# Forty-eight conditioning chunks moved to the second block, beside four panel places and a rotary exchange by transfer

## The chip, the cores and the metric

The kernel runs on one core of a Trainium2 chip. The metric is device time in microseconds (us), the median of several executions. The engines are named as the profile names them: PE (TensorE, with PEld for its weight loads), DVE (VectorE), ACT (ScalarE), POOL (GpSimd) and SP (SyncE, which only issues transfers here).

## What is computed

Two transformer blocks in a row on 256 tokens of width 2048, all in float32. The first block has two layers of two attentions side by side (GQA with rotary turns on q and k, and MLA), for 256 context and 256 latent tokens. The second block is a forgetting attention beside a gated recurrence (LRU), and then a PEER layer: the scores of 8 heads over product keys choose 16 experts of 16,384 per head and token. Every layer's input is modulated by a conditioning vector that goes through a large matrix of its own:

```python
def first_block(...):
    for l in range(DEPTH):                                  # 2 layers
        shift, scale, gate = jnp.split(sc @ w_ada[l] + b_ada[l], 3, axis=-1)
        h_lat = rms_norm(x, norm_g[l]) * (1.0 + scale[:, None]) + shift[:, None]
        lat_a, lat_b = mixer_inputs(h_lat, w_in[l], ...)    # 37 panels, q and k normed and turned
        ...
        x = x + gate[:, None] * merge_groups(o_a, lat_a[3], o_b, lat_b[3], w_out[l])
def second_block(...):
        mod = sc @ w_ada[l] + b_ada[l]
        sh1, sc1, ga1, sh2, sc2, ga2 = jnp.split(mod, N_ADA, axis=-1)
        h = _rmsnorm(x, g_mix[l]) * (1.0 + sc1[:, None, :]) + sh1[:, None, :]
        x = x + ga1[:, None, :] * _hybrid_mixer(h, w_in[l], ...)
        h = _rmsnorm(x, g_ffn[l]) * (1.0 + sc2[:, None, :]) + sh2[:, None, :]
        x = x + ga2[:, None, :] * _peer(h, peer_w_q[l], peer_k1[l], peer_k2[l], peer_u[l], peer_v[l])
def apply_rope(x, tables):
    x1, x2 = jnp.split(x, 2, axis=-1)
    return jnp.concatenate([x1 * cos - x2 * sin, x2 * cos + x1 * sin], axis=-1)
```

## The kernel before

**Panels.** Every projection's weights stream from HBM as panels of 1 MB (128 partitions by 2048 floats), each of which gives one tile of 128 outputs. SP issues their loads into a ring of places (`ring_at`, `slot_of`): three in the first block, six in the second. A load is issued when the panel that held its place has been split (`load_next`). A panel is split in two halves: ACT rounds a half to w_hi (L1625) and DVE subtracts to get w_lo (L1632). PE then makes three products for each piece (hi by hi, lo by hi, hi by lo; L1310), 48 matmuls a panel, 512 wide while context tokens are in the tile and 256 wide for latent tokens alone. There are four places for split halves, so DVE and ACT can be two panels ahead of PE.

**Stages.** From the span's start: first layer's input projection (37 panels) 118 to 505 us, GQA attention to 575, up-projection (7 panels) to 655, MLA attention to 740, output projection (16) to 922; second layer's input projection 945 to 1205, GQA to 1250, up-projection to 1320, MLA to 1372, output projection to 1465; second block's mixing stage (42 panels: f, lx, then q, k, v and LRU of 8 heads, ly) 1490 to 1776, its output projection (16) 1776 to 1876, the query projection of the PEER layer (16) 1890 to 1980, the keys' matmuls (L1319) and the choice of experts, then 128 panels of all experts (the dense stage, while the first tokens' rows are gathered) from 2000 to 2696, and the rest of the PEER layer to the end.

**Conditioning chunks.** The product with w_ada is not made on PE. Its 192 columns of 1 MB are 32 early ones and 160 chunks that are woven into the projections. POOL loads chunk n into one of two places (L1044) once chunk n - 2 has been used, and DVE multiplies it by the vector and sums along the row (`ada_chunk`: L2166, a read of the sum, and an addition of the bias L2169). The first 48 chunks do this twice, for context and latent. Where DVE does a chunk is a table: `ada_after` says how many come after each panel, filled by `spread` (a number of chunks over weights per panel). All 160 are made in the first block, and the second block's first panel load waits for the last of them.

**Rotary turn.** After the norm of a q or k group, PE swaps its two halves by a matmul with a permutation (L1148, at the panel `swap_at`), and DVE makes the turn with three operations a panel later (`dve_turns`, L2310 to L2312). In the up-projection four swaps are on PE (L1187), and their turns are `rotate` (L2327). PE's sum of squares of a group is L1140.

**Other names.** L1517 is a matmul of the attention's softmax, L2395 the normalising ahead of it; L1319 the small matmuls after a conv (L2456, DVE) in the mixing stage and those of the keys; L1374 the first matmul after a head's normalising (L2504) in the mixing stage; L2263 DVE's copy of a result out of PSUM, here of the transposed queries. `gate_d` is a column of the conditioning result that is written to HBM and read back as a row.

Of the kernel before, what the change touches and what calls it, by code (L numbers as in the profile page):

```python
# [26 lines left out]
P = 128  # L27
# [59 lines left out]
N_ADA = sum(ADA)  # L87

# [29 lines left out]
def build(nc, panels, ada, xin, cvec, cols_d, consts_d, bada_d, bf_d, peer_u, peer_v, gfin_d, out):  # L118
    plan = make_plan()
    ctx = ExitStack()  # L120
    with ctx:
# [41 lines left out]
        ring_at = [RING, RING + PANEL, ADAR, ADAR + PANEL, CACT, CACT + PANEL]  # L163
        dense_at = [RING, RING + PANEL, AR + 6144, CACT + D]
# [3 lines left out]
        slot_of = [None] * COND + [i % SLOTS if i < first_2 else (i - first_2 + SLOTS) % len(ring_at) for i in range(COND, first_u)]  # L168
# [99 lines left out]
        roped = sem("roped")  # L268
        s_ready = sem("s_ready")
# [44 lines left out]
        totals = dict(out=0, V=0, A=0, N=0, sq=0, ms=0, swap=0, unit=0, head=0, xn=0, ada=0, xh=0, xl=0, md=0, half=0, gate=0)  # L314
# [79 lines left out]
        def inside(st, groups, panels_of):  # L394
# [6 lines left out]
            for gr, made in zip(groups, panels_of):  # L401
# [10 lines left out]
                if "rope" in gr:  # L412
                    gr["swap_at"] = swap_at = max(ready_at, swap_at) + 1
                    gr["rope_at"] = swap_at + 1
                    totals["swap"] += 1

# [28 lines left out]
        for j, n in enumerate([2] * 5 + [1] * 12 + [2] * 4 + [1] * 16):  # L445
            ada_after[COND + 60 + j] = n
        spread(COND + 97, 9, [1] * 6 + [0])
        spread(COND + 104, N_ADA - 2 * DC - 147, [1] * 13 + [0] * 3)

        g = COND  # L450
        X = region(AR, DC, T2)
        for layer in range(DEPTH):
# [41 lines left out]
            if layer == 0:  # L494
                begun["next"], st["quad"], st["ahead"] = st, QUAD, 2 * QUAD
            g += 37
# [57 lines left out]
            st["ropes"] = [dict(rope=qr[:, i, S:T2], pair=1, sw=totals["swap"] + i, of=st["outs"][i]) for i in range(4)]  # L554
            totals["swap"] += 4
            g += 7
# [3 lines left out]
            if layer == 0:  # L560
                stage("load_c2", engines=("sp",))
# [20 lines left out]
            if layer == 0:  # L582
                summed["post"] = "c2"
# [8 lines left out]
            stage("store_x", x=X, gate=layer == DEPTH - 1, engines=("sp",))  # L592
# [97 lines left out]
        keys["choose"], keys["upto"] = 0, queries["k"]  # L690
        g += 1
# [108 lines left out]

        def half_freed(eng, m):
# [11 lines left out]
        def _(sp):  # L813
# [14 lines left out]
            def load_next(i):  # L828

                holder = holder_of[i]  # L830
                if holder is None or holder < COND + QUAD <= first_2 <= i:
                    if i >= first_2:
                        sp.wait_ge(ada_used, N_ADA - 2 * DC)
# [10 lines left out]
            for st in stages:  # L844
# [22 lines left out]
                elif st["kind"] == "store_x":  # L867
# [3 lines left out]
                    if st["gate"]:  # L871
                        a = ADA0[2] + 5 * DC
                        with nc.allow_non_contiguous_dma(reason="one column of the gates becomes a row"):
                            sp.dma_start(gate2_d.rearrange("o (c p) -> p (o c)", p=P),
                                         mod[:, a:a + DC, LAT:LAT + 1].rearrange("p a b -> p (a b)")).then_inc(gate2_out, 16)
# [39 lines left out]
                elif st["kind"] == "gemm":  # L915
                    gs = [o["g"] for o in st["outs"] if o["g"] is not None]
                    ahead = len(ring_at) if max(gs, default=0) + 1 >= first_2 else SLOTS
# [80 lines left out]
        def _(pool):  # L998
# [38 lines left out]
            for n in range(N_ADA - 2 * DC):  # L1037
                o = first_chunk.get(n - 2)
# [90 lines left out]
        def pe_inside(pe, st, step):  # L1129

            for gr in st["inside"]:
# [9 lines left out]
                if gr.get("swap_at") == step:  # L1141
                    if gr["sw"]:
                        pe.wait_ge(roped, gr["sw"])
                    if gr.get("stat", True):
                        pe.wait_ge(normed, gr["ms"] + 1)
                    else:
                        pe.wait_ge(evac[gr["made"][0]["eng"]], gr["made"][0]["ev"] + 1)
# [1739 lines left out]
```

## Time and profile before

| | before |
|---|---|
| median of 3 executions | 3216.72 us (3214.74 to 3217.26) |
| the profiled execution | 3216.67 us, its span 3214.9 us |
| mean granted clock of PE | 0.962 of full |
| busy: PE, DVE, ACT, POOL | 2915.2 (91%), 2459.4 (77%), 1230.5 (38%), 714.9 us (22%) |
| moved | 934.87 MB, 291 GB/s in the mean |

The times are those of whole executions on the chip; the span goes from the first to the last instruction of the one that was profiled. Busy shares are means over stages with different limits.

### The profile page before, as it was taken

What the parts mean: (1) busy time and instruction counts of PE and PEld (TensorE: products, weight loads), DVE (VectorE), ACT (ScalarE), POOL (GpSimd) and SP (SyncE); (2) the same over time, 40 slices, a digit from 0 to 9 for tenths busy, and PEclk for the clock granted to TensorE, in tenths of its full rate; (3) what the DMA queues carried; (4) which work ended last, traced back from release to release, by engine and by line L of the source; (5) the groups of instructions that cost most, each with busy time, mean ns of one, the idle gap of its engine ahead of it and who ended that gap; (6) DMA issues with size and microseconds to landing.
All of it is one profiled execution on the core that took longest, in us unless ns stands there. A gap on an engine that the chain in (4) does not pass through costs nothing.

```text
span 3214.9 us, 39706 instructions
## 1 busy us (share of the span) xinstructions
PE 2915.2 (91%) x15118; PEld 2329.1 (72%) x15118; DVE 2459.4 (77%) x3409; ACT 1230.5 (38%) x1885; POOL 714.9 (22%) x744
## 2 busy tenths in 40 slices
PE   7999999899999998999999999999999996756663
PEld 3677787777879997798999999888888885222221
DVE  2489996757878887588644655898989996988886
ACT  3332224444244345445535454444444442111111
POOL 0001100001310100051000000222222225777773
PEclk9999999999999999999999999999999998888877
DMA  9655673536859794377444544999999999999997
GB/s 392 262 209 195 253 287 128 197 118 249 314 217 339 285 369 170 150 283 268 155 148 145 184 171 159 415 413 416 403 417 405 414 396 367 390 409 409 409 410 311
DMA packets 164173, 934.87 MB, mean 291 GB/s; under 512 B 23824, under 2 KB 44560, under 8 KB 56720
## 3 DMA queue, kind: packets, MB, share of 16 engines
q0 software_dynamic: 75264, 503.46, 39.9%
q1 hardware_dynamic: 74896, 405.80, 32.4%
q10 hardware_dynamic: 13824, 23.07, 1.9%
q8 instruction: 121, 1.98, 0.2%
q14 instruction: 68, 0.56, 0.0%
HBM read 902.89 MB, written 29.37 MB: 290 GB/s over the span
## 4 chain that ended last, share of the span: by engine, by line
PE 65%; DVE 16%; DMA 8%; issue 4%; POOL 4%; ACT 2%; DVEq 0%; ACTq 0%; POOLq 0%; SPq 0%
PE psum L1310 32%; PE psum L1209 17%; DMA memh<-dots,memr 4%; DVE psum L2690 3%; DVE w_lo L1632 3%; PE psum L1507 3%; DVE junk L2166 2%; PE psum L1526 2%; PE psum L1260 2%; POOL memr L1077 2%; POOL memh L1065 1%; PE psum L1274 1%; DMA memr<-in_peer_v_dram,memr 1%; PE psum L1241 1%; PE psum L1448 1%
## 5 line engine op out<-in xcount | busy, mean ns | idle before, releaser
L1632 DVE TENSOR_TENSOR w_lo<-memr,w_hi 128x1024 fp32r<-128x1024 f32 x642 | 782.0, 1242 | 309.6 <-ACT w_hi L1625 309.0
L1625 ACT ACTIVATE w_hi<-memr 128x1024 fp32r<-128x1024 f32 x642 | 671.8, 1057 | 869.6 <-PE psum L1310 331.1
L1310 PE MATMUL psum<-h_hi,w_hi 128*128 128x512 f32 (+1 forms) x1600 | 558.0, 349 | 7.7 <-DVE w_lo L1632 7.2
L1310 PE MATMUL psum<-h_hi,w_lo 128*128 128x512 f32 (+1 forms) x1600 | 547.9, 342 | 0.0
L1310 PE MATMUL psum<-h_lo,w_hi 128*128 128x512 f32 (+1 forms) x1600 | 547.8, 342 | 0.0
L2166 DVE CUSTOM_DVE_ANT_0 junk<-memr 128x2048 bf16<-128x2048 f32 x208 | 486.9, 2341 | 38.0 <-DMA memr<-in_ada_dram 36.0
L1209 PE MATMUL psum<-w_hi,l_hi 128*128 128x512 f32 x1024 | 399.1, 390 | 3.9 <-DVE w_lo L1632 3.1
L1209 PE MATMUL psum<-w_hi,l_lo 128*128 128x512 f32 x1024 | 398.4, 389 | 0.0
L1209 PE MATMUL psum<-w_lo,l_hi 128*128 128x512 f32 x1024 | 398.4, 389 | 0.0
L1553 PE MATMUL psum<-memr,memh 128*128 128x512 f32 x448 | 246.0, 708 | 147.0 <-ACT memh L2085 118.3
L1044 POOL DMA_DIRECT2D memr<-in_ada_dram x160 | 86.6, 542 | 1188.8 <-DVE mod L2169 1060.6
L1310 PEld LDWEIGHTS psum<-h_hi,w_hi 128*128 128x128 f32 x1600 | 303.2, 189 | 48.1 <-DVE w_lo L1632 7.5
L1310 PEld LDWEIGHTS psum<-h_lo,w_hi 128*128 128x128 f32 x1600 | 303.2, 190 | 38.0 <-issue 3.4
L1310 PEld LDWEIGHTS psum<-h_hi,w_lo 128*128 128x128 f32 x1600 | 303.2, 189 | 35.2
L1553 PEld LDWEIGHTS psum<-memr,memh 128*128 128x128 f32 x448 | 98.9, 229 | 293.3 <-ACT memh L2085 146.6
L1310 PE MATMUL psum<-l_hi,w_hi 128*128 128x256 f32 x848 | 242.8, 286 | 0.0
L2690 DVE SCALAR_TENSOR_TENSOR psum<-memr,memh,psum 128x2048 f32<-128x2048 f32 x98 | 230.7, 2354 | 13.0 <-DMA memr<-in_peer_v_dram,memr 5.6
L1310 PE MATMUL psum<-l_hi,w_lo 128*128 128x256 f32 x848 | 239.9, 283 | 0.0
L1310 PE MATMUL psum<-l_lo,w_hi 128*128 128x256 f32 x848 | 239.9, 283 | 0.0
L1209 PEld LDWEIGHTS psum<-w_hi,l_hi 128*128 128x128 f32 x1024 | 192.2, 188 | 45.7 <-DVE w_lo L1632 4.9
L1209 PEld LDWEIGHTS psum<-w_lo,l_hi 128*128 128x128 f32 x1024 | 192.2, 188 | 40.1
L1209 PEld LDWEIGHTS psum<-w_hi,l_lo 128*128 128x128 f32 x1024 | 192.2, 188 | 39.6
(335 smaller groups left out, 4684.2 us busy)
## 6 DMA issues: line engine op xcount, KB each, us to landing
memr<-in_panels_dram SPq DMA_DIRECT2D x341, 1024.0 KB, 7.5
memr<-in_ada_dram POOLq DMA_DIRECT2D x160, 1024.0 KB, 5.2
dots<-sq ACTq DMA_DIRECT2D x64, 256.0 KB, 9.8
memh<-in_panels_dram SPq DMA_DIRECT2D x10, 1024.0 KB, 13.5
memr<-in_xin_dram SPq DMA_DIRECT2D x4, 1024.0 KB, 8.6
memr<-in_panels_dram SPq DMA_DIRECT2D x8, 512.0 KB, 16.1
gstore<-sq ACTq DMA_DIRECT2D x16, 256.0 KB, 2.8
memh<-gstore SPq DMA_DIRECT2D x2, 2048.0 KB, 8.0
```

What stands on the lines that cost most here:

```text
L1044: pool.dma_start(adar[:, n % 2, :], ada[n]).then_inc(ada_in[n % 2], 16)
L1077: pool.indirect_dma_start(out=row_views[r % NSLOT], out_offset=None, in_=peer_v[:, :], in_offset=bass.IndirectOffsetOnAxis(ap=idx[:, EARLY ...
L1209: ins = pe.matmul(bank(2 * (group % 2) + t), x_[:, kc, t * P:t * P + P], u_[:, c, :], start=kc == 0 and j == 0, stop=kc == DC - 1 and j == 2)
L1260: ins = pe.matmul(bank(o["bank"])[:, 0:o["w"]], w_[:, at, :], x_[:, c, :], start=c == 0 and j == 0, stop=c == RC - 1 and j == 2)
L1310: ins = pe.matmul(bank(o["bank"])[:, 0:o["w"]], w_[:, c, :], x_[:, kc, :], start=kc == 0 and j == 0, stop=kc == DC - 1 and j == 2)
L1507: ins = pe.matmul(b[:, 0:nk], lt, rh, start=j == 0, stop=j == len(u["s"]) - 1)
L1526: ins = pe.matmul(bank(O_BANK + u["hn"] % 2)[:, u["col"]:u["col"] + P], u["v"][c], probT[:, u["n"] % 2, c * P:c * P + P], start=c == 0, st ...
L1553: ins = pe.matmul(bank(b), diags[:, q % DIAGS, :], row_views[r % NSLOT][:, 512 * b:512 * b + 512], start=first and i == 0, stop=m in (HEAD ...
L1625: act.activation(hi, a, ACT.Copy).then_inc(hi_ready, 1)
L1632: dve.tensor_tensor(lo_, a, hi.bitcast(F32), ALU.subtract).then_inc(lo_ready, 1)
L2166: chain(dve.tensor_tensor_reduce(junk[:, :], w, cact[:, v_, :], 1.0, 0.0, ALU.mult, ALU.add, mod[:, a, m:m + 1]))
L2690: dve.scalar_tensor_tensor(sums_dve, row, by, sums_dve, ALU.mult, ALU.add).then_inc(row_added, 1)
```

## The change

There are five parts.

1. Of the 160 chunks 112 stay in the first block (`ADA_FIRST`) and 48 are made in the second: 24 in the mixing stage by a list of zeros and ones, 8 in its output projection, and 16 in the query projection, one per panel. In the first block the input projections have 42 and 32 instead of 46 and 46, the up-projections 3 and 4 instead of 14 and 9 (none at the first three panels), the output projections 19 and 13 instead of 32 and 13.
2. The late chunks have one place (`ada_place`), and POOL issues the load of chunk n when chunk n - 1 has been used (`lag`). DVE writes the product over the chunk, where before it wrote to a scratch tile of bf16.
3. The second block's panels have four places instead of six (`SECOND`).
4. The 20 single rotary groups of q and k are no longer swapped on PE. ACT issues two transfers from SBUF to SBUF, each of half a tile (64 partitions by 256 floats), into one of two buffers; DVE turns them two panels after instead of one. The pairs of the up-projection keep PE's swap.
5. The second block's conditioning vector is loaded after the first layer's store, and its silu made in the second input projection; the store of `gate_d` comes after the keys' panel load and waits for all chunks.

The core of the diff:

```diff
+ADA_FIRST = N_ADA - 2 * DC - 3 * DC
...
+        SECOND = (5, 0, 3, 1)
...
-        slot_of = [None] * COND + [i % SLOTS if i < first_2 else (i - first_2 + SLOTS) % len(ring_at) for i in range(COND, first_u)]
+        slot_of = [None] * COND + [i % SLOTS if i < first_2 else SECOND[(i - first_2) % len(SECOND)] for i in range(COND, first_u)]
...
-                    gr["rope_at"] = swap_at + 1
+                    gr["rope_at"] = swap_at + (1 if gr["pair"] else 2)
...
-        spread(COND, 46, [0] * 5 + [1.1] * 12 + [1.4] * 18 + [0] * 2)
-        spread(COND + 37, 14, [1] * 6 + [0])
-        spread(COND + 44, 32, [1] * 14 + [0] * 2)
...
+        spread(COND, 42, [0] * 5 + [1.2] * 12 + [1.35] * 18 + [0] * 2)
+        spread(COND + 37, 3, [0] * 3 + [1] * 3 + [0])
+        spread(COND + 44, 19, [1] * 14 + [0] * 2)
...
+        for j, n in enumerate([0] + [1, 0] * 4 + [0, 1, 0, 1] + [0, 1, 0] + [1, 1, 0] * 6 + [1] * 5 + [0] * 3):
+            ada_after[first_2 + j] = n
+        spread(first_2 + 42, 8, [1] * 14 + [0] * 2)
+        spread(first_2 + 58, 16, [1] * 16)
...
+        def ada_place(n):
+
+            return (n % 2, n // 2) if n < ADA_FIRST else (0, ADA_FIRST // 2 + n - ADA_FIRST)
...
-                o = first_chunk.get(n - 2)
+                lag = 2 if n < ADA_FIRST else 1
+                o = first_chunk.get(n - lag)
...
-                    pool.wait_ge(ada_used, n - 1)
-                pool.dma_start(adar[:, n % 2, :], ada[n]).then_inc(ada_in[n % 2], 16)
+                    pool.wait_ge(ada_used, n - lag + 1)
+                slot, _ = ada_place(n)
+                pool.dma_start(adar[:, slot, :], ada[n]).then_inc(ada_in[slot], 16)
...
+                if gr.get("swap_at") == step and not gr["pair"]:
+                    act.wait_ge(normed, gr["ms"] + 1)
+                    if gr["moves"] >= 2:
+                        act.wait_ge(roped, moved_before[gr["moves"]])
+                    for a, b in ((0, HD // 2), (HD // 2, 0)):
+                        act.dma_start(exchanged[gr["moves"] % 2][a:a + HD // 2, :],
+                                      gr["rope"][b:b + HD // 2, :]).then_inc(exchange_in[gr["moves"] % 2], 16)
...
-                chain(dve.tensor_tensor_reduce(junk[:, :], w, cact[:, v_, :], 1.0, 0.0, ALU.mult, ALU.add,
+                chain(dve.tensor_tensor_reduce(junk[:, :] if n < ADA_FIRST else w, w, cact[:, v_, :], 1.0, 0.0, ALU.mult, ALU.add,
```

On DVE, at the end of the query projection, the order before is a row of splits and then the two copies of the transposed queries (L2263):

```order
L2337 TENSOR_TENSOR l_lo<-memr,l_hi 128x256 x5
L1632 TENSOR_TENSOR w_lo<-memr,w_hi 128x1024 x31
L2263 COPY memr<-psum 128x512 x2
L2611 COPY memr<-consts 128x1
L2612 COPY memr<-memh 128x256
```

After the change (L1649 is the split, L2191 and L2194 the chunk, L2288 the copy):

```order
L1649 TENSOR_TENSOR w_lo<-memr,w_hi 128x1024 x2
L2191 ISA memr,mod<-memr 128x2048
L2191 ISA mod 128x1
L2194 TENSOR_SCALAR mod<-mod,bada 128x1
L1649 TENSOR_TENSOR w_lo<-memr,w_hi 128x1024 x2
L2191 ISA memr,mod<-memr 128x2048
L2191 ISA mod 128x1
L2194 TENSOR_SCALAR mod<-mod,bada 128x1
L2288 COPY memr<-psum 128x512 x2
L2641 COPY memr<-consts 128x1
```

Between each panel's two splits and the next panel's there is now a chunk, 16 times, and the last one stands ahead of the copies.

On PE, in the second layer's input projection, this stands before between two panels of which the first is followed by a group's swap and the next group's sum of squares:

```order
L1310 MATMUL psum<-h_lo,w_hi 128x256
L1310 MATMUL psum<-h_hi,w_lo 128x256
L1148 MATMUL psum<-memr,consts 128x256 [waits normed,roped]
L1140 MATMUL psum<-sq,ones 128x256 [waits sq_ready,rinv_ready]
L1310 MATMUL psum<-h_hi,w_hi 128x256 [waits lo_ready,evac_act]
```

And after, at the same place:

```order
L1323 MATMUL psum<-h_lo,w_hi 128x256
L1323 MATMUL psum<-h_hi,w_lo 128x256
L1158 MATMUL psum<-sq,ones 128x256 [waits sq_ready,rinv_ready]
L1323 MATMUL psum<-h_hi,w_hi 128x256 [waits lo_ready,evac_act]
```

The swap with its two waits is gone from PE; the sum of squares and its waits are the same.

## Rows read from the trace of the kernel before

**Rows 1.** Windows: length, then busy us of PE, PEld, DVE, ACT, POOL; PEclk, DMA share, GB/s.

```profile
616.80:623.80 7.00, 5.03 (x12) 3.98 (x13) 6.90 (x12) 0.00 (x0) 0.56 (x2) 0.51 0.76 300
945.00:1205.00 260.00, 257.91 (x1764) 240.22 (x1763) 221.20 (x270) 106.56 (x147) 31.99 (x50) 1.00 0.88 329
1272.20:1279.00 6.80, 6.05 (x26) 5.88 (x27) 6.70 (x11) 1.33 (x2) 0.53 (x1) 0.50 0.79 306
...
1890.00:1980.00 90.00, 89.64 (x749) 89.43 (x748) 42.20 (x42) 40.70 (x55) 0.00 (x0) 1.00 0.44 164
2000.00:2696.00 696.00, 690.15 (x3040) 570.22 (x3040) 628.84 (x668) 307.22 (x336) 157.73 (x135) 1.00 0.99 406
```

**Rows 2.** Chain of waits, query projection's end: start, us, what.

```profile
1897.14 80.64 PE psum L1310 x672
...
1979.89 7.40 PE psum L1319 x64
```

**Rows 3.** What PE waited for, 118 to 1490 us: total, times, longest.

```profile
PE psum L1517 <- DVE sq L2395: 10.8, 14, 2.6
PE psum L1187 <- DVE memr L2327: 8.6, 2, 4.4
PE psum L1310 <- DVE w_lo L1632: 7.2, 5, 3.1
PE psum L1260 <- DVEq L2760: 4.3, 2, 2.3
PE psum L1148 <- DVE memr L2312: 3.0, 3, 2.1
PE psum L1241 <- DVE h_lo L2337: 2.5, 3, 1.3
```

**Rows 4.** Timeline, DVE and POOL, one chunk: start, us, instruction [idle before].

```profile
992.27 2.28 DVE L2166 CUSTOM_DVE_ANT_0 junk<-memr 128x2048 bf16<-128x2048 f32 x1
...
994.59 0.21 DVE L2169 TENSOR_SCALAR mod<-mod,bada 128x1 f32<-128x1 f32 x1
...
995.10 0.53 POOL L1044 DMA_DIRECT2D memr<-in_ada_dram  x1 [10.51 <-DVE mod L2169]
```

**Rows 5.** The chunk loads, whole span, then last output projection.

```profile
DMA to landing us min/median/max: 4.9/5.2/13.5
...
DMA to landing us min/median/max: 5.0/6.9/8.3
```

**Rows 6.** Timeline, PE, a swap and the sum behind it.

```profile
1036.12 0.59 PE L1148 MATMUL psum<-memr,consts 128*128 128x256 f32 x2
1036.55 0.59 PE L1140 MATMUL psum<-sq,ones 128*128 128x256 f32 x2
```

**Rows 7.** DMA issues, second input projection: count, KB each, median us to landing.

```profile
gstore<-sq ACTq DMA_DIRECT2D x15, 128.0 KB, 6.9
```

**Rows 8.** Timeline, DVE and PE, start of the second GQA attention.

```profile
1207.65 2.29 DVE L2166 CUSTOM_DVE_ANT_0 junk<-memr 128x2048 bf16<-128x2048 f32 x1 [2.63 <-DMA memr<-in_ada_dram]
...
1212.90 0.63 PE L1517 MATMUL psum<-consts,sq 128*128 128x128 f32 x4 [2.56 <-DVE sq L2395]
```

**Rows 9.** Timeline, mixing stage: an lx panel on PE, then a head, DVE and PE.

```profile
1544.61 1.35 PE L1319 MATMUL psum<-memr 128*128 128x256 f32 x5 [1.48 <-DVE memr L2456]
...
1709.15 1.22 DVE L1632 TENSOR_TENSOR w_lo<-memr,w_hi 128x1024 fp32r<-128x1024 f32 x1 [0.83 <-ACT w_hi L1625]
1711.34 1.23 DVE L1632 TENSOR_TENSOR w_lo<-memr,w_hi 128x1024 fp32r<-128x1024 f32 x1 [0.97 <-ACT w_hi L1625]
...
1712.67 0.35 DVE L2504 TENSOR_SCALAR sq<-sq,stat 128x256 f32<-128x256 f32 x1
...
1713.08 0.44 PE L1374 MATMUL psum<-consts,sq 128*128 128x128 f32 x2
```

**Rows 10.** Timeline, DVE, start and end of the query projection.

```profile
1894.42 1.23 DVE L1632 TENSOR_TENSOR w_lo<-memr,w_hi 128x1024 fp32r<-128x1024 f32 x1 [1.32 <-ACT w_hi L1625]
...
1978.25 0.69 DVE L2263 COPY memr<-psum 128x512 f32<-128x512 f32 x1 [0.94 <-PE psum L1290]
```

More of the change, by code:

```diff
@@ L268, in build @@
         roped = sem("roped")
+        exchange_in = [sem(f"exchange_in{i}") for i in range(2)]
         s_ready = sem("s_ready")
@@ L313, in build @@
         stages = []
-        totals = dict(out=0, V=0, A=0, N=0, sq=0, ms=0, swap=0, unit=0, head=0, xn=0, ada=0, xh=0, xl=0, md=0, half=0, gate=0)
+        totals = dict(out=0, V=0, A=0, N=0, sq=0, ms=0, swap=0, turned=0, moved=0, unit=0, head=0, xn=0, ada=0, xh=0, xl=0, md=0, half=0, gate=0)
         split_out = []
@@ L413, in inside @@
                     gr["swap_at"] = swap_at = max(ready_at, swap_at) + 1
-                    gr["rope_at"] = swap_at + 1
+                    gr["rope_at"] = swap_at + (1 if gr["pair"] else 2)
                     totals["swap"] += 1
+                    gr["moves"] = totals["turned" if gr["pair"] else "moved"]
+                    totals["turned" if gr["pair"] else "moved"] += 1
         def add(st, made):
@@ L495, in build @@
                 begun["next"], st["quad"], st["ahead"] = st, QUAD, 2 * QUAD
+            if layer == 1:
+                st["post"] = "c2"
             g += 37
@@ L553, in build @@
             st["sides"] = kr
-            st["ropes"] = [dict(rope=qr[:, i, S:T2], pair=1, sw=totals["swap"] + i, of=st["outs"][i]) for i in range(4)]
+            st["ropes"] = [dict(rope=qr[:, i, S:T2], pair=1, sw=totals["swap"] + i, moves=totals["turned"] + i, of=st["outs"][i])
+                           for i in range(4)]
             totals["swap"] += 4
+            totals["turned"] += 4
             g += 7
@@ L591, in build @@
                     o["gained"] = ("final_g", out_chunk(o["n"] - summed["outs"][0]["n"]))
-            stage("store_x", x=X, gate=layer == DEPTH - 1, engines=("sp",))
+            stage("store_x", x=X, engines=("sp",))
+            if layer == 0:
+                stage("load_c2", engines=("sp",))
         X = X[:, :, S:T2]
@@ L690, in build @@
         keys["choose"], keys["upto"] = 0, queries["k"]
+        stage("store_gate", engines=("sp",))
         g += 1
@@ L870, in _ @@
                     nout += 1
[L871 to L875, printed above, removed]
+                elif st["kind"] == "store_gate":
+                    sp.wait_ge(ada_used, N_ADA - 2 * DC)
+                    a = ADA0[2] + 5 * DC
+                    with nc.allow_non_contiguous_dma(reason="one column of the gates becomes a row"):
+                        sp.dma_start(gate2_d.rearrange("o (c p) -> p (o c)", p=P),
+                                     mod[:, a:a + DC, LAT:LAT + 1].rearrange("p a b -> p (a b)")).then_inc(gate2_out, 16)
                 elif st["kind"] == "load_gain":
@@ L916, in _ @@
                     gs = [o["g"] for o in st["outs"] if o["g"] is not None]
-                    ahead = len(ring_at) if max(gs, default=0) + 1 >= first_2 else SLOTS
+                    ahead = len(SECOND) if max(gs, default=0) + 1 >= first_2 else SLOTS
                     upto = min(max(gs) + 1 + ahead, first_u + SLOTS) if gs else nxt
@@ L1140, in pe_inside @@
                     pe.matmul(bank(SUM_BANK)[:, 0:w], ones[:, :], sq[:, n % 2, 0:w], start=True, stop=True).then_inc(sq_used, 1)
[L1141 to L1147, printed above, removed]
-                    pe.matmul(bank(SWAP_BANK)[:, 0:S], con("swap2" if gr["pair"] else "swap", P), gr["rope"],
+                if gr.get("swap_at") == step and gr["pair"]:
+                    pe.wait_ge(evac[gr["made"][0]["eng"]], gr["made"][0]["ev"] + 1)
+                    pe.matmul(bank(SWAP_BANK)[:, 0:S], con("swap2", P), gr["rope"],
                               start=True, stop=True).then_inc(swapped, 1)
@@ L1569, in build @@
         fm = sb("fm", [P, S])
+        exchanged = [fm[:, :], region(AR + 8704, RC, T2)[:, RC - 1, 0:S]]
+        moved_before = {}
+        for gr in (gr for s_ in stages for gr in s_.get("inside", ()) if "rope" in gr and not gr["pair"]):
+            moved_before[gr["moves"] + 2] = gr["sw"] + 1
         def raw_panel(g):
@@ L1664, in taken @@
                     act.preload_act_table_set("natural_log_exp_and_others")
-                if st.get("post") == "c2" and p_ == 1:
+                if st.get("post") == "c2" and p_ == 2:
                     act.wait_ge(c2_in, 16)
@@ L2571, in taken @@
                     dve_gated(dve, p_ - LY0 - 1)
+                for j in range(o["ada"]):
+                    ada_chunk(dve, o["ada0"] + j, chain)
                 if p_ == LY0 + 6:
```

26 lines of the change are left out of this document (13 added, 13 removed).

## The prediction, made before the changed kernel was run

> **What bounds the kernel now.** I read the table of windows first. In every stage that the change touches TensorE (PE) is busy nearly throughout: 257.91 of 260 us in the second layer's input projection, 89.64 of 90 in the query projection; in the dense stage both PE (690.15 of 696) and the DMA engines (0.99) are full [rows 1]. So a matmul saved on PE, or a wait of PE removed, shortens the time one for one, and the dense stage can't give anything back: it starts when the keys are through. The chain of waits at the query projection's end says the same: 672 matmuls of L1310 in one piece of 80.64 us, then transposes and copies, then the 64 key matmuls of 7.40 us [rows 2]. 672 are 14 panels of 48, so a panel of 256-wide matmuls takes 80.64 / 14 = 5.76 us, 0.12 a matmul. The list of what PE waited for gives the places in the first block where it stands: in all 10.8, 8.6, 7.2, 4.3, 3.0 and 2.5 us, all for DVE [rows 3].
>
> **What a chunk costs.** On DVE it takes 2.5 us, from the read's start at 992.27 to the addition's end at 994.59 + 0.21 = 994.80; POOL issues the next load 0.30 us later, at 995.10 [rows 4]. A load needs 4.9 us at least and 5.2 in the median from issue to landing, and in the last output projection 6.9 in the median [rows 5]; I take 5.1 where one load is under way at a time. Before, two loads are under way at once and none of this shows: of 160 chunks few wait.
>
> **Gains, first block.**
> - Rotary swaps. A swap of L1148 starts at 1036.12, what follows it at 1036.55: 0.43 us of PE [rows 6]. 20 go: 8.6 us. With them go PE's waits for the turn (L1148, 3.0 us in 3) [rows 3]. What takes their place is hidden: two DMA issues on ACT, which is busy 106.56 of 260 us there [rows 1]; the transfers (64 KB each, half a tile) are nearest to the gate stores of 128 KB from the same queue, 6.9 us to landing [rows 7], and the turn now comes two panels after, over 11 us. If the cover went, DVE would stand and PE behind it (second rival).
> - Up-projections. L1187 waits 8.6 us in 2 for the turn of L2327 [rows 3], since DVE is behind with chunks put at the first panels. The new list has none at panels 0 to 2: 8.6 us. After each wait PE ran at half the granted clock: 0.51 and 0.50 in the 7 us behind, with 5.03 and 6.05 us busy [rows 1]; work that takes 5.03 there takes half at full clock, so (5.03 + 6.05) / 2 = 5.5 us come back. Together 14.1.
> - A chunk of the second input projection waited 2.63 us for its landing and held the softmax behind it, PE 2.56 [rows 8]. Fewer chunks there: 2.0. The out-projection's chunks, 45 to 31 over both layers, free L1310's waits for w_lo in part: of 7.2 I take 1.5.
> Sum 8.6 + 3.0 + 14.1 + 2.0 + 1.5 = 29.2.
>
> **Losses, second block.** Per panel of 5.76 us DVE has two splits of 1.23 us, so a chunk of 2.5 fits in time; what counts is what stands behind it in DVE's order.
> - Mixing stage, 24 chunks. At the lx panels the convolution is already late for PE (1.48 us at L1319 [rows 9]); a chunk ahead of it costs its 2.5 once, with the next 3 in all. In heads 1 and 2 DVE also has the recurrence: 2.5 each. In heads 3 to 7 the normalising of L2504 (from 1712.67) ends as L1374 starts on PE (1713.08); a chunk before the two splits eats their idle times of 0.83 and 0.97 and leaves 2.5 - 1.8 = 0.7 late [rows 9], five times 3.5. With 0.5 for the ly panels 3 + 5 + 3.5 + 0.5 = 12. The bounds: nothing but the first 3, and 24 x 2.5 = 60 if none had cover; the rows at the heads put it near 12, and I take 3 to 20.
> - Output projection, 8 chunks in 14 panels: 0.5.
> - Query projection, 16 chunks, one per panel. The late chunks have one place, and the load of chunk n waits until chunk n - 1 has been used. So the chain is addition, POOL, load, read: 0.30 + 5.1 + 2.5 = 7.9 us a chunk, against PE's 5.76 us a panel. DVE splits a panel, then waits for that panel's chunk, and only then splits the next; PE gets a panel each 7.9 us. DMA isn't the limit (share 0.44 there [rows 1]; two MB in 7.9 us). The first panel's split ends at 1894.42 + 1.23 = 1895.65 [rows 10], the first chunk at 1898.1, the sixteenth at 1898.1 + 15 x 7.9 = 2016.6; 2 more for panel and gain loads that collide at the start: 2018.6. Behind it stand DVE's copies of the transposed queries, which opened the keys at 1978.25 [rows 10]. So + 40.4.
> - The keys. PE has then idled some 10 us. After idle times of 4 us the clock fell to half for 7 us [rows 1], and so the keys' 7.40 us [rows 2] lose about 3.
> Sum 12 + 0.5 + 40.4 + 3 = 55.9.
>
> In the load's price the Trainium skill differs a little. "DMA: Bandwidth & Descriptors", in its part on the two components of a transfer's cost, has about 2.0 us fixed plus the bytes at the full rate of all engines, which for 1 MB comes to 4.4 us (an estimate from that page). No load in this trace is that quick (4.9 at least [rows 5]), and by the page the query projection would lose about 30 us and the total be near 3233.
>
> Nothing else weighs: the gate's store is moved behind the keys, and with it one collision of panel loads; four panel places keep loads about two panels ahead, when one panel's split frees the place that is loaded, over 11 us before its use against 4.9 for a load.
>
> The profiled execution took 3216.67 us, the median of the three times is 3216.72, so the sum needs no shift: 3216.67 - 29.2 + 55.9 = 3243.4, in round figures 3243.5.
>
> **The rivals.**
> 1. The forecast: one-place chain at 7.9 us a panel. 0.60.
> 2. Its loads land as in the last output projection, 6.9 instead of 5.1: 15 x 1.8 = 27 more, 3271. For it: here too a panel load is issued just ahead. Against it: the DMA share there is far higher. 0.13.
> 3. The exchange does not pay: DVE becomes the bound in the second input projection. A q panel's period falls from 6.62 (5.76 + two times 0.43) to 6.19 us, while DVE has 2 x 1.23 + 2.5 and about four operations of 0.4: 6.5. Over 16 panels that is 5 us behind, which the four split halves mostly absorb, and the stage's mean stands against it (221.20 of 260 busy, with 14 chunks or 35 us to go [rows 1]). If it holds, or the transfers come late, the 11.6 is lost: 3255. 0.08.
> 4. The clock. A pause of 2.1 us in each 7.9 in the query projection lets the granted clock fall for the whole stage. The rows show a fall after pauses over 4 us, and a return while PE worked [rows 1, 3]; for pauses of 2 us there is no row. At 1.2 GHz a panel takes 11.5 us, 16 take 184 instead of 118: 3310. 0.04. The Trainium skill's page "TensorE: Matmul & The Clock Gate" has the clock depend on sustained activity, which speaks for this case; the trace agrees only for the longer pauses.
> 5. Not slower: DVE's relief reaches every wait of PE on DVE in the first block. The six of [rows 3] add to 36.4; 15.1 of them is counted already (3.0 + 8.6 + 2.0 + 1.5), so 21.3 more: 3222. The same end is reached from the other side when the chain in the query projection closes at 6.5 us a panel, a landing of 3.7, which no row shows. It decides from 20.3 us more gain than I count (3223). For it: all these waits name DVE. Against it: most are in attention, where DVE's own work, not a chunk, is what PE waits for. 0.12.
> 6. The change is not what it says: the order of instructions shows both the missing swap and the chunk between the splits, so only a size can differ. 0.03, on either side.
>
> **How the numbers follow.** A difference under 0.2% (6.4 us) is about what a measurement of this kernel can't tell from no change. The likeliest case gives 3243.5. The range leaves out rival 4 and the outer half of rival 5, and at the top takes in rival 2: 3224 to 3272. The mixing stage's bounds (3 to 20 for 12) and the page's 30 for 40 lie inside. Slower: nearly all of case 1 (0.58), 0.13, 0.08, 0.04, 0.01 of the fifth and 0.02 of the sixth: 0.86. Same: 0.02 + 0.06 + 0.01 = 0.09. Faster: 0.05 of the fifth.
>
> **What the changed profile would show.** No swap row in the input projections; PE in the second one busy some 10 us less, and its next stage 12 us or so earlier. No wait of several us at the up-projections' pair matmuls, and a clock of 1.00 behind them. In the query projection 16 chunk reads about 7.9 us apart, each waiting for its own load for about 2.5 us; PE waiting some 2 us a panel for w_lo; the stage over 30 us longer. Keys on half clock. The dense stage unchanged in length. I am wrong if those reads stand 6 us apart (the load is quicker than any seen), if the split of a panel isn't held by the chunk before it, or if PE's clock in the stage is near 0.5.

## The result, and the profile after

| | before | changed |
|---|---|---|
| median | 3215.73 us (4 runs, 3209.65 to 3217.26) | 3251.63 us (4 runs, 3248.28 to 3260.44) |
| ratio | | 1.0119 (95% interval 1.0095 to 1.0144) |
| span of the profiled execution | 3214.9 us | 3246.5 us |
| busy: PE, DVE | 2915.2, 2459.4 us | 2912.4, 2457.8 us |

The changed kernel is 1.2% slower, about 38 us by the ratio. The engines do the same work; what is new is idle time of PE. To find where, I set the 642 splits of panel halves on DVE (L1632 before, L1649 after) side by side: the same split does the same work in every kernel here, so the distance of two chosen splits is the length of a stage. The table gives the length before, and the difference to it for each profiled execution of this study (us; the runs are told below).

```
stage                  opening  in0    up0    out0   in1    up1    out1   mix    out2   query  keys   dense  rest
before                 129.5    458.1  163.8  199.7  310.3  117.8  118.7  302.6  93.9   75.9   30.9   680.9  532.8
changed                -4.8     -3.0   -7.8   -0.1   -10.9  -6.3   +1.4   +13.8  -0.9   +44.8  +6.0   +0.4   -1.0
e_exchange_only        -3.1     +7.3   -0.7   +0.0   -0.1   -0.2   +0.5   +0.2   +1.3   -0.0   -0.0   -0.7   -0.7
e_alternate            -3.3     -2.9   -7.8   -0.1   -8.5   -6.1   +14.5  +12.1  -0.9   +5.3   -1.4   -0.2   -0.7
e_two_places           -1.7     -2.4   -6.8   -0.1   -11.4  -7.0   +4.1   +18.4  +0.6   +10.7  +5.3   -0.4   +1.0
e_dense_swap           +3.0     -3.1   -7.7   -0.0   -10.9  -7.0   +0.9   +14.8  +0.6   +36.7  +9.0   -0.5   -0.2
f_root_first           -3.2     -0.5   +0.3   -0.1   -2.4   -0.3   +3.1   +0.0   +0.0   -0.0   -0.0   +0.6   +0.0
f_no_exchange          -3.9     -4.2   -8.6   +0.2   -8.1   -7.0   -0.5   +17.1  +0.6   +45.1  +6.3   +0.6   -0.5
f_best_pe              -2.3     -4.4   -8.4   -0.1   -1.9   -7.0   +0.5   +29.2  +3.1   +9.3   -1.0   +0.2   +0.8
f_best_ex              -3.1     -9.8   -7.8   -0.1   -9.2   -7.0   +1.1   +32.5  +4.1   +9.6   -1.1   -0.5   -0.1
g_changed_root_first   -3.2     -9.8   -7.8   +0.0   -12.1  -6.1   -1.1   +13.8  -0.9   +43.8  +6.0   +0.2   +1.0
g_best                 -1.4     -8.8   -7.8   +0.1   -7.0   -7.0   +0.8   +13.8  +0.6   +0.7   +0.0   +0.9   -0.3
```

The stages are bounded by splits 8, 78, 92, 124, 198, 212, 246, 330, 358, 386, 392 and 640 (counted from 0). A bound lies some panels inside its stage, at the split that goes through when PE has begun there, so "in" holds the input projection with the GQA attention behind it, and "up" the up-projection with the MLA attention. The opening moves by several us from run to run, in kernels whose opening is the same, and is left out of all sums below. Within a stage runs that do the same there agree to 1 or 2 us, at times 3, so smaller differences carry nothing.

Of the changed kernel, first the windows (length, busy us of PE, PEld, DVE, ACT, POOL; PEclk, DMA share, GB/s) that answer to [rows 1]: the second layer's input projection, the query projection and its end, the keys, the dense stage.

```profile
924.00:1184.00 260.00, 259.84 (x1772) 241.38 (x1771) 195.77 (x240) 116.98 (x160) 26.78 (x38) 1.00 0.78 286
1900.00:1984.00 84.00, 69.11 (x519) 67.07 (x519) 50.07 (x52) 23.93 (x31) 5.80 (x11) 0.94 0.65 249
1984.00:2008.00 24.00, 8.62 (x64) 7.54 (x62) 12.05 (x14) 4.69 (x7) 1.06 (x2) 0.78 0.46 181
2008.80:2018.90 10.10, 10.07 (x64) 9.91 (x64) 3.91 (x19) 4.82 (x13) 0.00 (x0) 0.72 0.86 31
2033.00:2729.00 696.00, 689.96 (x3039) 569.93 (x3037) 629.06 (x667) 306.50 (x335) 158.75 (x136) 1.00 1.00 406
```

PE is busy 69.11 of 84 us where it was busy 89.64 of 90, and the DMA engines are at 0.65, so neither is the bound. The 64 key matmuls take 10.07 us at a granted clock of 0.72 (0.50 until 2014.4 us, 1.00 behind), where [rows 2] had 7.40. The dense stage is as it was.

The chain of waits in the query projection (start, us, what), two rounds of it:

```profile
1892.40 5.02 DMA memr<-in_ada_dram
...
1897.44 2.29 DVE memr L2191
...
1899.77 0.22 DVE mod L2194
1900.00 0.28 issue
1900.28 4.93 DMA memr<-in_ada_dram
...
1905.24 2.29 DVE memr L2191
...
1907.58 0.23 DVE mod L2194
1907.80 0.28 issue
1908.09 5.05 DMA memr<-in_ada_dram
```

From load to load it is 1900.28 - 1892.40 = 7.88 and 1908.09 - 1900.28 = 7.81 us: load, read, addition, issue, and no panel's work in it. The loads' time to landing in that stretch, and what DVE's reads there waited for (us, times) and what PE waited for from 1880 to 2025:

```profile
DMA to landing us min/median/max: 4.9/5.0/5.5
```

```profile
DMA memr<-in_ada_dram: 48.5, 14
```

```profile
PE psum L1323 <- DVE w_lo L1649: 23.0, 12, 6.1
PE psum L1332 <- DVE memr L2288: 8.4, 1, 8.4
```

PE waits 1.9 us in the mean for a split that stands behind a chunk on DVE, 12 times. L1332 is the keys' matmul, and DVE's copy ahead of it stands behind the last chunk.

The end of the stage holds something that the forecast did not have. DVE, then SP, then ACT:

```profile
1987.50 1.21 DVE L1649 TENSOR_TENSOR w_lo<-memr,w_hi 128x1024 fp32r<-128x1024 f32 x1
1996.49 1.23 DVE L1649 TENSOR_TENSOR w_lo<-memr,w_hi 128x1024 fp32r<-128x1024 f32 x1 [7.77 <-ACT w_hi L1642]
1997.63 2.28 DVE L2191 CUSTOM_DVE_ANT_0 memr<-memr 128x2048 f32<-128x2048 f32 x1
...
2005.47 2.29 DVE L2191 CUSTOM_DVE_ANT_0 memr<-memr 128x2048 f32<-128x2048 f32 x1 [3.04 <-DMA memr<-in_ada_dram]
...
2007.94 1.28 DVE L2288 COPY memr<-psum 128x512 f32<-128x512 f32 x2
```

```profile
1988.74 0.80 SPq L835 DMA_DIRECT2D memr<-in_panels_dram  x2
```

```profile
1995.40 1.06 ACT L1642 ACTIVATE w_hi<-memr 128x1024 fp32r<-128x1024 f32 x1 [16.45 <-DMA memr<-in_panels_dram]
```

The split at 1987.50 is the last of the query panels, and the one at 1996.49 is the first of the dense stage. Its panel goes to the first ring place, which by `SECOND` held the very last query panel; so its load is issued when that is split (1988.74), and the last two chunks stand on DVE behind the split that waits for it. The load of the chunk that is read at 1997.63 was issued at 1987.88, and no load of that stretch took over 5.5 us, so it had landed by 1993.4. Before the change, with six places, that load was issued at 1951.63 and the split made at 1970.33, 19 us later.

In the mixing stage PE waits for the normalising of a head (total, times, longest), before and after:

```profile
PE psum L1374 <- DVE sq L2504: 0.7, 2, 0.4
```

```profile
PE psum L1387 <- DVE sq L2532: 8.7, 8, 2.9
```

All its waits in that stage add to 8.0 us before and 17.7 after, 9.7 more. The granted clock fell to 0.50 once in the stage before (at 1774 us, behind the norm) and three times after (at 1516, 1584 and 1755 us, the first two behind waits of 2.5 and 2.9 us). By the length of these falls, with PE busy throughout, the two more of them cost an estimated 3.4 us. Together that is 13.1 of the 13.8.

### The profile page after: what moved, and what is told of

It is laid out like the page before. It is cut to its first block, busy times and chain, and to the rows that moved or that the text cites. A ratio compares the mean times of both kernels' runs of the same rounds, so it can differ in the third digit from the quotient of the medians.

```text
span 3246.5 us, 39663 instructions
## 1 busy us (share of the span) xinstructions
PE 2912.4 (90%) x15078; PEld 2330.4 (72%) x15078; DVE 2457.8 (76%) x3409; ACT 1230.9 (38%) x1885; POOL 722.6 (22%) x744
## 4 chain that ended last, share of the span: by engine, by line
PE 62%; DVE 18%; DMA 11%; issue 4%; POOL 3%; ACT 2%; DVEq 0%; ACTq 0%; POOLq 0%; SPq 0%
PE psum L1323 28%; PE psum L1222 17%; DMA memh<-dots,memr 4%; DVE w_lo L1649 4%; DVE psum L2720 3%; PE psum L1273 3%; PE psum L1520 3%; DMA memr<-in_ada_dram 3%; PE psum L1539 2%; DVE memr L2191 2%; DMA memr<-in_panels_dram 2%; POOL memr L1095 2%; POOL memh L1083 1%; PE psum L1287 1%; DMA memr<-in_peer_v_dram,memr 1%
## 5 line engine op out<-in xcount | busy, mean ns | idle before, releaser
L1649 DVE TENSOR_TENSOR w_lo<-memr,w_hi 128x1024 fp32r<-128x1024 f32 x642 | 783.9, 1247 | 263.4 <-ACT w_hi L1642 262.3
L2191 DVE CUSTOM_DVE_ANT_0 junk<-memr 128x2048 bf16<-128x2048 f32 x160 | 373.0, 2332 | 13.5 <-DMA memr<-in_ada_dram 11.8
L2720 DVE SCALAR_TENSOR_TENSOR psum<-memr,memh,psum 128x2048 f32<-128x2048 f32 x98 | 230.8, 2355 | 13.1 <-DMA memr<-in_peer_v_dram,memr 5.5
```

What stands on the lines that cost most here:

```text
L1649: dve.tensor_tensor(lo_, a, hi.bitcast(F32), ALU.subtract).then_inc(lo_ready, 1)
L2191: chain(dve.tensor_tensor_reduce(junk[:, :] if n < ADA_FIRST else w, w, cact[:, v_, :], 1.0, 0.0, ALU.mult, ALU.add, mod[:, a, m:m + 1]))
L2720: dve.scalar_tensor_tensor(sums_dve, row, by, sums_dve, ALU.mult, ALU.add).then_inc(row_added, 1)
```

## The experiments

Each label's time is its median beside the kernel before on the same chip (3215.7 us in the first set, 3217.2 in the second, 3216.7 in the third).

**The exchange alone.** The kernel before with part 4 of the change and nothing else.

> The kernel before with the rotary exchange by transfers alone; all chunks and places as before. The sum of the prediction: 20 swaps of 0.43 us and PE's 3.0 us of waits for the turn go, so 11.6 us faster than before, near 3204. The rival (the vector engine becomes the bound in the second input projection, or the transfers come late): no gain, near 3216, with waits of PE for w_lo in that stage that take the place of the swaps.

Measured: 3222.74 us, ratio 1.0029 (1.0018 to 1.0040), 0.3% slower, and so slower than the theory and the rival both had it. The 20 swaps are gone and the time went up, +7.3 us in the first layer's input projection and nothing gained elsewhere. What PE waited for from 118 to 500 us there:

```profile
PE psum L1145 <- ACT psum L1662: 6.4, 2, 4.0
PE psum L1310 <- DVE w_lo L1636: 5.8, 3, 5.0
```

The first row is new: PE's sum of squares waits for ACT's root of the group before. The changed kernel has it too (4.7 us in 2), and its timeline tells why (DVE, then ACT, then PE):

```profile
206.16 0.43 DVE L2340 TENSOR_TENSOR memr<-memr,fm 128x256 f32<-128x256 f32 x1
```

```profile
206.67 1.12 ACTq L1667 DMA_DIRECT2D fm<-memr  x2
207.89 0.66 ACT L1674 ACTIVATE psum<-psum,eps_t 128x512 f32<-128x512 f32 x1 [5.28 <-issue]
```

```profile
209.22 1.13 PE L1158 MATMUL psum<-sq,ones 128*128 128x512 f32 x2 [2.33 <-ACT psum L1675]
```

ACT stands at the transfers, which wait for the buffer `fm` until DVE has turned the group of two before (206.16 + 0.43 = 206.59), and that turn stands behind a chunk. ACT's root is queued behind the transfers, and PE's sum behind the root. In the second layer PE waits for a root once more (945 to 1208 us):

```profile
PE psum L1145 <- ACT psum L1662: 2.4, 1, 2.4
```

ACT also waited longer for panels there, 40.3 us in 14 times against 24.9 in 10, but PE had no wait for w_lo in that stretch, so the late panels are not shown to have cost anything. The waits do not account for all of the missing gain of this stage; that part stays open.

**The exchange behind the root.** The same kernel, with the two transfers in a loop of their own after the one that holds the root:

```diff
+            for gr in st["inside"]:
                 if gr.get("swap_at") == step and not gr["pair"]:
                     act.wait_ge(normed, gr["ms"] + 1)
...
```

> The kernel before with the exchange by transfers, as in the first run, but ACT issues the two transfers of a step behind that step's root instead of ahead of it. In the first run PE's sum of squares waited 6.7 us in two places of the first layer's input projection for ACT's root, which stood behind an exchange whose group had not been normed yet. Theory: these waits and the slow clock behind them go, 8 to 10 us, near 3214. Rival: ACT stands at the exchange all the same, the next split comes late in the root's stead, and nothing is gained: near 3222.

Measured: 3211.56 us, ratio 0.9979 (0.9970 to 0.9989). The row of PE waiting for ACT's root is gone, the first layer's input projection went from +7.3 to -0.5 and the second's to -2.4. The order of two things on ACT's queue was worth 11 us by the medians, and 6 by the stages (a sum of +6.8 against +0.9), of which 7.8 lie in the first input projection; the last output projection has +3.1 here, where nothing was changed. Against the kernel before, the exchange so ordered brings 2.9 us in the two input-projection stages, not 11.6. In the first one the swaps' time is saved, but PE's waits for w_lo rose from 3.8 to 6.6 us (one of 5.0), and the clock was at half more often (an estimated 3 us more).

**The changed kernel without its exchange, and with it behind the root.** `f_no_exchange` puts PE's swap back, `g_changed_root_first` makes the edit above.

> The changed kernel with PE's swap in its old place and the turn one panel after; chunks and places as changed. By the prediction's sum the exchange brought 11.6 us, so this would be slower than the changed kernel, near 3263. By what the first run showed (the exchange alone 7 us slower than before) it brings nothing where chunks are dense and panel loads late; here there are fewer chunks, so between 3245 and 3253.

> The changed kernel with one edit: ACT issues the exchange of a step behind that step's root. On the kernel before this edit brought 11 us (7.8 of them in the first layer's input projection). Theory, that the changed kernel's exchange brought nothing because of the same wait (7 us of PE's sum of squares for ACT's root there): 7 to 10 us faster than the changed kernel, near 3243, nearly all of it in the first layer's input projection. Rival, that the relief in chunks had already covered it: no change, 3251.

Measured: 3253.75 us (ratio 1.0104, 1.0085 to 1.0123) and 3245.86 us (1.0092, 1.0077 to 1.0107). Taking the exchange out of the changed kernel changes nothing that the times can tell. Stage by stage it cost 1.2 us in the first input projection (-3.0 against -4.2), gained 2.8 in the second and 3.3 in the mixing stage, which holds none of it: about what such differences scatter. Behind the root the first input projection goes from -3.0 to -9.8, as expected; the times, 5.8 us apart, agree but could not show it alone.

**Eight chunks in the query projection instead of 16.** One at every second panel:

```diff
-ADA_FIRST = N_ADA - 2 * DC - 3 * DC
+ADA_FIRST = N_ADA - 2 * DC - 3 * DC + 8
...
-        for j, n in enumerate([0] * 3 + [1] * 25 + [0] + [1] * 7 + [0]):
+        for j, n in enumerate([0] * 3 + [1] * 14 + [2] * 4 + [1] * 15 + [0]):
...
-        spread(COND + 104, ADA_FIRST - 100, [1] * 13 + [0] * 3)
+        spread(COND + 104, ADA_FIRST - 105, [1] * 13 + [0] * 3)
...
-        spread(first_2 + 58, 16, [1] * 16)
+        for j in range(0, 16, 2):
+            ada_after[first_2 + 58 + j] = 1
```

> The changed kernel with 8 chunks instead of 16 in the query projection, at every second panel; the other 8 are in the first block (7 in the second input projection, 2 more in its output projection, less one). Theory of the one-place chain: chunks 11.5 us apart find their load landed (7.9 us suffice), PE keeps 5.76 us a panel, and of the 50 us lost from the query projection's start to the keys' end all but about 5 come back (those 5 by the first dense panel's late load): with 3 us more in the first block near 3209. Rival, that each chunk costs DVE or the memory a fixed 3 us: half of 50 comes back, near 3227.

Five of the eight chunks went to the second input projection and three to the output projection behind it, not seven and one as written there (the changed kernel has 12 chunks in that output projection, not the 13 of the section on the change).

Measured: 3224.40 us, ratio 1.0032 (1.0020 to 1.0044). The time alone lies nearer to the rival (3227) than to the theory (3209); the stages decide. Query projection and keys went from +50.8 to +3.9: half the chunks took away 92% of the loss, so the cost does not go by number. I had missed the price of the chunks that went back. The last output projection's 15 chunks in 13 panels put two behind each of two panels, 2 x 2.5 + 2 x 1.23 = 7.5 us of DVE against 5.76 of PE, and the second of each pair stood besides for its load (1.84 and 2.81 us). The stage cost 14.5 us. What PE waited for from 1330 to 1470:

```profile
PE psum L1324 <- DVE w_lo L1650: 12.1, 5, 5.2
```

Two of these waits, of 5.2 and 5.0 us, are at the pairs. Behind them the clock fell: from 1370 to 1470 us the mean granted clock was 0.91, where before it was 1.00.

**Two places for the late chunks.** The number and place of chunks as changed, with three panel places:

```diff
-        SECOND = (5, 0, 3, 1)
+        SECOND = (0, 1, 5)
...
-            return (n % 2, n // 2) if n < ADA_FIRST else (0, ADA_FIRST // 2 + n - ADA_FIRST)
+            return n % 2, n // 2
...
-                lag = 2 if n < ADA_FIRST else 1
+                lag = 2
```

> The changed kernel with two places for the late chunks, loads again two ahead, and three panel places instead of four in the second block; where the chunks are made is unchanged. Theory: the chain addition, issue, load, read no longer closes per chunk, so the query projection runs at 5.76 us a panel in spite of its 16 chunks, and the time falls by about 45 us to near 3207. Rival, that the number of chunks costs, not their place: no change in the query projection, near 3250. With three panel places late panel loads may cost some of the gain; they would show as waits of the scalar engine for panels.

Measured: 3226.47 us, ratio 1.0032 (1.0021 to 1.0042), where 3207 was expected. Query projection and keys fall from +50.8 to +16.0 with all 16 chunks still in them. The waits from 1880 to 2000, DVE and then PE:

```profile
DVE memr L2191 <- DMA memr<-in_ada_dram: 12.2, 7, 4.2
```

```profile
PE psum L1323 <- DVE w_lo L1649: 3.0, 3, 1.7
```

The waits for chunk loads fell from 48.5 to 12.2 us and PE's for splits from 23.0 to 3.0. In the rest of the +16.0 panels are late: from 1880 to 2025 us ACT waited 50.9 us in 15 times for them (19.8 in 3 in the changed kernel), and PE stood 5.9 us behind one such wait at the projection's end. The edit changes chunk places and panel places together, so this price of three panel places is read from the waits and not isolated. The mixing stage's +18.4 shows no such price: `f_no_exchange`, with four panel places, has +17.1 there.

**The first dense panel's place.**

```diff
-        dense_at = [RING, RING + PANEL, AR + 6144, CACT + D]
+        dense_at = [RING + PANEL, RING, AR + 6144, CACT + D]
...
-        holder_of += [holder[0], holder[1]]
+        holder_of += [holder[1], holder[0]]
```

> The changed kernel with the first two places of the dense stage exchanged, so that the first dense panel goes to a place that is free two query panels earlier. In the changed kernel that panel's split stood ahead of the last two chunks and waited 7.77 us for the load. Theory: 4.6 us come back at the query projection's end, near 3247. Rival, that the wait only overlaps the chunk's own load: within 1 us of the changed kernel, 3251.

Measured: 3251.29 us, ratio 1.0107 (1.0090 to 1.0124). By its median (3251.63 for the changed kernel) the rival holds, but the medians can't tell 5 us here: the opening alone differs by 7.8 us between the two profiled executions. The stages can: 36.7 + 9.0 = 45.7 against 44.8 + 6.0 = 50.8, so 5.1 us came back. The last chunk is read where the chain puts it, with no dense split waiting ahead (DVE):

```profile
2001.79 2.29 DVE L2191 CUSTOM_DVE_ANT_0 memr<-memr 128x2048 f32<-128x2048 f32 x1 [2.99 <-DMA memr<-in_ada_dram]
...
2004.26 2.35 DVE L1649 TENSOR_TENSOR w_lo<-memr,w_hi 128x1024 fp32r<-128x1024 f32 x2
2009.57 2.29 DVE L2191 CUSTOM_DVE_ANT_0 memr<-memr 128x2048 f32<-128x2048 f32 x1 [2.96 <-DMA memr<-in_ada_dram]
```

**A better spread, first try.** With the dense places exchanged, once with PE's swap and once with the exchange behind the root:

```diff
+ADA_FIRST = N_ADA - 2 * DC - 3 * DC + 2
...
+        for j, n in enumerate([0] * 3 + [1] * 33 + [0]):
...
-... [1, 1, 0] * 6 + [1] * 5 + [0] * 3):
+... [1, 1, 0] * 6 + [1] * 7 + [0]):
...
+        for j, n in enumerate([1, 1, 0] * 5 + [0] + [1, 1, 0] * 5 + [0]):
+            ada_after[first_2 + 42 + j] = n
```

> The swap on PE as before; 114 chunks in the first block (42, 3, 19 and 33, 4, 13), none at the first three up-projection panels; 46 in the second: 26 in the mixing stage, 10 in its output projection and 10 in the query projection, two panels of three each so that the one-place chain of 7.9 us has 8.6 us a chunk; the first dense panel in the place that is free earlier. Theory: of the changed kernel's losses the query projection's 50 us go but for about 3, the relief of the first block stays (some 20 us without the exchange), the mixing stage costs 15: near 3210, some 6 us faster than before. Rival, that chunks in the query projection cost by number: 10 of 16 of the loss stay, near 3235.

> As the run before it, but with the exchange by transfers issued behind the root. If the exchange pays where chunks are few (in the second layer PE's time in the projection fell by about 4 us), this is 4 to 8 us faster than its twin with the swap on PE, near 3204; if ACT's stand at the exchange costs what it saves, the two are equal.

Measured: 3234.60 us (ratio 1.0051, 1.0039 to 1.0064) and 3229.10 us (1.0040, 1.0026 to 1.0054). Both missed by 25 us, and the mixing stage says where: +29.2 and +32.5 instead of +13.8. Two more chunks at its last panels, seven in a row, left the last one so late that the norm behind it waited. (`g_best`, below, has the changed kernel's list again there, and +13.8.) PE from 1740 to 1790, the changed kernel and then `f_best_ex`:

```profile
PE psum L1231 <- DVEq L2790: 2.6, 1, 2.6
```

```profile
PE psum L1231 <- DVEq L2791: 12.3, 1, 12.3
```

That is 9.7 us more, and the mean granted clock from 1740 to 1800 us was 0.83 against 0.97, which is some 8 us more of work (an estimate: 60 x 0.14). It is the chain of one place once more: seven chunks of 7.9 us behind seven panels of 5.76 fall back by 2.1 a panel. Between the twins the exchange behind the root is worth 5.4 us in the first input-projection stage and 7.3 in the second, 12.7 together. Later stages give 4.3 of it back (3.3 in the mixing stage, 1.0 in the output projection behind it), and the medians are 5.5 us apart, with intervals of the ratios that overlap.

**A better spread, second try.**

```diff
-ADA_FIRST = N_ADA - 2 * DC - 3 * DC
+ADA_FIRST = N_ADA - 2 * DC - 3 * DC + 8
...
+        for j, n in enumerate([0] * 3 + [1] * 14 + [2] * 5 + [1] * 14 + [0]):
...
+        spread(COND + 97, 5, [0] * 3 + [1] * 3 + [0])
+        spread(COND + 104, ADA_FIRST - 107, [1] * 13 + [0] * 3)
...
+        for j in range(0, 16, 2):
+            ada_after[first_2 + 58 + j] = 1
```

> The exchange behind the root, the first dense panel in the earlier free place, 120 chunks in the first block (42, 3, 19 and 38, 5, 13) and 40 in the second: 24 in the mixing stage as in the changed kernel, 8 in its output projection, 8 in the query projection at every second panel. From the stages of the runs so far against before: input projections -10 and -8, up-projections and attention -8 and -6, mixing stage +12, the rest within 1 us each: 20 us faster than before, near 3197. Rival, that the six more chunks of the second input projection and up-projection cost as those of the last output projection did (14.5 us for 2 panels with two chunks): near 3210.

Measured: 3205.11 us, ratio 0.9964 (0.9951 to 0.9978): 11.6 us faster than before, the fastest kernel here and 1.4% faster than the changed one. By stages it gains 14.0 (the sum without the opening), where 20 were expected; the mixing stage's +13.8 is left. The rival, a price for the chunks put back into the second input projection, held in part: that stage has -7.0, where `g_changed_root_first` has -12.1.

## Why the prediction was right

The time, 3251.6 us, lies in the range, and the forecast of a slower kernel and its main cause held. That it came so near is in part luck: the first block's sum was met by two large errors in opposite directions, told below. Point by point:

- **The query projection.** The step "0.30 + 5.1 + 2.5 = 7.9 us a chunk" measured 7.8 to 7.9, the landing 5.0 in the median; the two experiments on it (fewer chunks, or two places) show that the chain of one place is the cause. By the Trainium skill's "DMA: Bandwidth & Descriptors", the part on the two components, 1 MB would have been an estimated 4.4 us; this trace, with one load at a time and the engines at 0.65, has none under 4.9. The sum of query projection and keys was mis-sized, 50.8 us for 43.4. What failed is the sentence that four panel places cost nothing: 5.1 of the missing 7.4 us are the first dense panel, whose place had been given to the last query panel. Most of the rest is the second chunk's load, which took 9.7 us to landing, with two panel loads under way and a third issued 0.9 us behind it; I had given 2 us to that. A reading was off too, without a price: a chunk stands between the splits of a panel's two halves (split 360, the chunk, split 361), not between two panels. The second rival, 6.9 us a load, failed: 5.0 in the median from 1890 to 2010 us, 5.5 at most.
- **The keys on a slow clock.** 10.07 - 7.40 = 2.7 for 3, with half clock over the first part only.
- **The clock in the query projection.** The rival that pauses of 2 us bring the clock down for the stage failed: the granted clock was 0.94 with PE busy 69.11 of 84 us. It was not untouched, though: it fell to 0.50 around 1927, 1951 and 1975 us and was 1.00 between, with no pause of PE over 2.4 us in that stretch. These falls cost nothing: each took the place of one of PE's pauses for a split (PE waits for a split 12 times, not once a panel), since the chain set the pace. The rule of "TensorE: Matmul & The Clock Gate" in the Trainium skill, in its part "What's actually happening", that the clock is held down by default and activity lifts it, is borne out only as far as the keys: 0.72 there, after PE had been busy 8.6 of 24 us.
- **The mixing stage.** 13.8 for 12, the output projection -0.9 for 0.5. The trace bears out the terms of the heads: two waits of 2.5 and 2.9 us (heads 1 and 2, counted at 5) and six of 0.5 to 0.6 (counted at 3.5). The wait at an lx panel rose by 1.1 for 3, and the sum had no term for the clock, some 3.4. So the near hit of this term is in part luck as well.
- **The rotary exchange.** The term of 11.6 failed in the changed kernel: without the exchange the time is the same and the first block 1.5 us shorter. So the outcome of the third rival, an exchange that does not pay, came true by another path than its own. The failed step is "what takes their place is hidden". The cost was looked for in the length of ACT's issues and of the transfers, and not in the wait for the buffer and in what stands behind it on ACT's queue: the root (4.7 us of PE's waits in the first input projection). The 3.0 of waits for the turn were counted here, but fewer chunks took them away by themselves: with PE's swap, `f_no_exchange` has 0.2 of them. Behind the root, the exchange shortens the two input-projection stages of the changed kernel by 5.6 + 4.0 = 9.6 us (`g_changed_root_first` against `f_no_exchange`), by 12.7 between the twins, and by 2.9 in the kernel before with its dense chunks. What the whole kernel gains is less sure, 5 to 8 us by the medians, and clear of the noise only on the kernel before (ratio 0.9979).
- **The relief from chunks.** Counted at 17.6 (14.1 + 2.0 + 1.5), measured at 28.2 by `f_no_exchange` (-4.2 - 8.6 + 0.2 - 8.1 - 7.0 - 0.5). The up-projections came as predicted, 15.6 for 14.1, with a clock of 1.00 from 559 to 639 us and no wait of PE for a pair's turn. The two input-projection stages gave 12.3, of which 2.0 was counted. What PE waited for in the second of them, before, and then in `f_no_exchange`:

```profile
PE psum L1517 <- DVE sq L2395: 4.4, 3, 2.6
PE psum L1148 <- DVE memr L2312: 2.1, 1, 2.1
```

```profile
PE psum L1535 <- DVE sq L2418: 1.2, 2, 0.9
```

Before, the clock was at half behind the longest of these waits, and in `f_no_exchange` it was 1.00 throughout:

```profile
1214.20:1221.00 6.80, 5.28 (x19) 3.92 (x19) 2.44 (x7) 3.20 (x8) 0.00 (x0) 0.50 0.93 355
```

The waits that went, 3.2 + 2.1, and half of the 5.28 us that PE was busy on the half clock, 2.6, add to 7.9 of the 8.1; the sum had priced the clock behind the up-projections' waits but not behind this one. In the first of the two stages the wait for w_lo fell from 3.8 to 0.6. So the first block's sum, 26.7 measured for 29.2, was met by two errors, of 13 and 11 us, in opposite directions, and the fifth rival, that relief reaches more of PE's waits, was half true.

What stays open: no run changed the mixing stage alone, so its 14 us are read from PE's waits and clock and not tested; and the exchange alone, before the root, lost more in the second layer than its waits show.

## What to carry to other kernels

A buffer place that is refilled only when its last content has been used turns load, issue and use into one chain; compare its length with the period of the work that it is woven into (7.9 against 5.76 us here), and where it is longer, place fewer or give it two places. A transfer issued from a computing engine's queue can cost by its wait, through what is queued behind it, and not by its own length, as the root here: put the work that others wait for ahead of it. When a ring is shortened, look up which place the next stage's first load will need and who holds it last.

## What the runs showed of the hardware

The read of a chunk took 2.29 us whether its product went to a bf16 scratch tile or, in float32, over the chunk itself. With PE pausing about 2 us in each 7.9, the granted clock was 0.94 in the mean, full but for three short falls to 0.50; it was 0.72 over the keys after 24 us in which PE was busy for 8.6.
